# Shift and scale rows of the second layer summed by VectorE, and two small products on different rows of TensorE's array

### Which function is being tuned?

```python
cond = jax.nn.silu(c)[:, None, :]
cond_ctx = jax.nn.silu(c_ctx)
for i in range(DEPTH):
    shift, scale, gate = jnp.split(cond @ ada_w[i] + ada_b[i], 3, axis=-1)
    shift_c, scale_c, gate_c = jnp.split(cond_ctx @ ada_w[i] + ada_b[i], 3, axis=-1)
    h = rmsnorm(x, norm_g[i]) * (1.0 + scale) + shift
    hc = rmsnorm(ctx, norm_g[i]) * (1.0 + scale_c) + shift_c
    ...
    x = x + gate * o
```

```python
w_log = -jax.nn.softplus(-(w0 + jnp.tanh(sh(wd, mu_lora[0])) @ w2)) - 0.5
a = jax.nn.sigmoid(a0 + sh(ad, mu_lora[1]) @ a2)
```

### Which lines change?

The list of rows made on TensorE now leaves out the second layer's shift and scale. The loop has a modulation tile in every second step instead of each, and VectorE does 64 row sums in it, one a unit and two in each unit with b equal to 1. The condition is widened by eight groups of four transposes during the first projections, into X, whose two halves hold the widened condition and the two row buffers; so X, the residual, is loaded a second time afterwards. The weights of the learning rate are rolled by 64 rows on the host, so that the two products of a direction lie on different halves of the array.

```diff
-PE_ROWS = [(layer, c) for layer in range(3) for c in range(8 * (layer == 2), 12)]
+PE_ROWS = [(layer, c) for layer in range(3) for c in range(8 * (layer > 0), 12)]
...
 # TensorE, first projections: four transposes each, after six matmuls of tile t
-            firsts(swa_first, swa_item, 0, 0)
+            firsts(swa_first, swa_item, 0, 0, lambda t: wide_condition(t, 0, "swa") if t < 8 else None)
 # TensorE, loop
-                if n < 64:
-                    mod_tile(8 + n // 4, b)
+                if n < 64 and b % 2 == 1:
+                    m = 2 * h + b // 2
+                    mod_tile(8 + m // 4, m % 4)
...
-                if b == 0 and 0 < n <= 64:
-                    mod_flip(8 + n // 4 - 1)
+                if b == 0 and h > 0 and h % 2 == 0:
+                    mod_flip(8 + h // 2 - 1)
 # TensorE, scan, phase "key"
-                    for m, bank in ((0, b0), (1, b1)):
-                        claim(bank, "lora_read", 2 * q + m)
-                        pe.wait_ge(s_lora, 16 * (j + 1))
-                        pe.wait_ge(*on("lora_tanh", 1))
-                        pe.matmul(ps[:, bank, :], LO[64 * d:64 * d + 64, m, :], flat(LW[64 * d:64 * d + 64, m]), ...)
+                    claim(b0, "lora_read", 2 * q)
+                    claim(b1, "lora_read", 2 * q + 1)
+                    pe.wait_ge(s_lora, 16 * (j + 1))
+                    pe.wait_ge(*on("lora_tanh", 1))
+                    for m, bank in ((0, b0), (1, b1)):
+                        rows = slice(*halves[d ^ m])
+                        pe.matmul(ps[:, bank, :], LO[rows, m, :], flat(LW[rows, m]), ...)
 # ScalarE, first projections
-            firsts(swa_first, swa_item, 0)
+            firsts(swa_first, swa_item, 0, lambda t: condition_wide(t, "swa", lambda i: X[:, i, :]) if t < 8 else None)
 # VectorE
+            rows = row_sums(1, 2 * KT, "swa", rows_in, swa_landed, [XF[:, 0:2048], XF[:, 2048:4096]],
+                            Y[:, 14:16, :].rearrange("p k n -> p (k n)").bitcast(BF16))
...
                     normed(swa_unit(n))
+                    for _ in range(2 if b == 1 else 1):
+                        next(rows, None)
...
             gain(1, "norm_g", KT)
+            dve.wait_ge(s_again, 32)
 # GpSimd's queue
+            pool.wait_ge(*on("h_scaled", KT - 1))
+            for t in range(2 * KT):
+                if t >= 2:
+                    pool.wait_ge(*on("swa_row", t - 2))
+                pool.dma_start(rows_in[t % 2], w_in[order.index(("mod_out1", t))]).then_inc(swa_landed[t % 2], 16)
+            pool.wait_ge(*on("swa_row", 2 * KT - 1))
+            pool.dma_start(X[:, :, 0:T], x_in).then_inc(s_again, 16)
+            pool.dma_start(X[:, :, T:TT], ctx1_in).then_inc(s_again, 16)
```

More of the change, by code:

```diff
@@ L304, in bass_two_blocks @@
         mla_wide = lambda i: X[:, 8 * (i // 4) + 2 * (i % 4):8 * (i // 4) + 2 * (i % 4) + 2, T:TT]
+        s_again = S.sem("x_in_again")
+        swa_landed = [S.sem(f"swa_landed{i}") for i in range(2)]
         row_landed = [S.sem(f"row_landed{i}") for i in range(2)]
@@ L556, in h_in, with firsts @@
                 return lambda k: pe.wait_ge(*on("h_made", KT * layer + k))
-            def firsts(todo, item, v0, h_layer):
+            def firsts(todo, item, v0, h_layer, beside=lambda t: None):
                 old = None
@@ L564, in firsts @@
                     go(work, 6)
+                    beside(t)
                     if old and old[0] != "v":
@@ L827, in scan_phase @@
                 if phase == "key":
+                    claim(b0, "lora_read", 2 * q)
+                    claim(b1, "lora_read", 2 * q + 1)
+                    pe.wait_ge(s_lora, 16 * (j + 1))
+                    pe.wait_ge(*on("lora_tanh", 1))
                     for m, bank in ((0, b0), (1, b1)):
-                        claim(bank, "lora_read", 2 * q + m)
-                        pe.wait_ge(s_lora, 16 * (j + 1))
-                        pe.wait_ge(*on("lora_tanh", 1))
-                        pe.matmul(ps[:, bank, :], LO[64 * d:64 * d + 64, m, :], flat(LW[64 * d:64 * d + 64, m]), start=True, stop=True).then_inc(*up("lora", 2 * q + m))
+                        rows = slice(*halves[d ^ m])
+                        pe.matmul(ps[:, bank, :], LO[rows, m, :], flat(LW[rows, m]), start=True, stop=True).then_inc(*up("lora", 2 * q + m))
                 elif phase == "norm":
@@ L1014, in modulate, with firsts @@
                 ins.then_inc(*up("h_made", n))
-            def firsts(todo, item, v0):
+            def firsts(todo, item, v0, beside=lambda t: None):
                 for t, (kind, i, source, w) in enumerate(todo):
+                    beside(t)
                     if kind != "v":
@@ L1055, in act_program @@
                     gate_tanh(h - 1, ("swa_in", 24 + h - 1), 1, TT)
-                if b == 0 and 0 < n <= 64:
-                    mod_copy(8 + n // 4 - 1)
+                if b == 0 and h > 0 and h % 2 == 0:
+                    mod_copy(8 + h // 2 - 1)
                 if b == 2 and n < 60:
@@ L1386, in gain @@
             def gain(layer, name=None, col=0):
-                if layer == 2:
-                    dve.wait_ge(*on("mla_row", 2 * KT - 1))
+                if layer in (1, 2):
+                    dve.wait_ge(*on(("swa_row", "mla_row")[layer - 1], 2 * KT - 1))
                 elif layer < 3:
@@ L1487, in dve_program @@
                     normed(swa_unit(n))
+                    for _ in range(2 if b == 1 else 1):
+                        next(rows, None)
                 if b == 3 and n < 60:
                     head_turned(i, dst, P)
-                if b == 0 and 0 < n <= 64:
-                    mod_made(8 + n // 4 - 1)
+                if b == 0 and h > 0 and h % 2 == 0:
+                    mod_made(8 + h // 2 - 1)
                 if b == 1 and h > 0:
@@ L1646, in dve_program @@
                 for d in range(2):
-                    lo, hi = 64 * d, 64 * d + 64
+                    lo, hi = halves[d ^ j]
                     u, nb = views(RAW[j], d, lo, hi)
@@ L1908, in bass_two_blocks @@
         pe_program()
-        order = taken + [("mod_out2", t) for t in range(2 * KT)] + [("mod_out3", t) for t in range(48)]
+        order = taken + [("mod_out1", t) for t in range(2 * KT)] + [("mod_out2", t) for t in range(2 * KT)] + [("mod_out3", t) for t in range(48)]
         sp_program()
@@ L1945, in sources @@
         w[f"mod{layer}"] = mod_tiles(i[("ada_w", "mod_w_2")[layer // 2]][layer % 2], np)
+    w["ev_in"][33] = np.roll(w["ev_in"][33].reshape(P, KT, P), 64, 2).reshape(P, D)
     for b, name in enumerate(("ada_w", "mod_w_2")):
@@ L1978, in vectors @@
     v["sink"] = np.broadcast_to(np.asarray(i["swa_sink"]).reshape(1, 16), (P, 16))
-    v["mu_lora"] = np.stack([i["rw_mu_lora_2"][0][:, j].reshape(P) for j in range(2)], 1)
+    v["mu_lora"] = np.stack([np.roll(i["rw_mu_lora_2"][0][:, j].reshape(P), 64 * j) for j in range(2)], 1)
     rows = [i["rw_mu_rkv_2"][0][d, j] for d in range(2) for j in range(3)]
@@ L1989, in lay_out @@
     con, cnt = constants()
-    lora = np.stack([i[n][0].reshape(P, 8, P).transpose(1, 0, 2) for n in ("rw_w2_2", "rw_a2_2")], 2)
+    lora = np.stack([np.roll(i[n][0].reshape(P, 8, P).transpose(1, 0, 2), 64 * m, 1) for m, n in enumerate(("rw_w2_2", "rw_a2_2"))], 2)
     tokens = lambda a: np.ascontiguousarray(a[0].T.reshape(KT, P, T).transpose(1, 0, 2))
```

### What does the profiler show before the change?

One profiled execution on the slowest core, in us unless ns is written; L12 is line 12 of the kernel. 1 busy time (PEld: TensorE's weight loads), 2 busy tenths in 40 slices (PEclk: granted clock), 3 DMA queues, 4 the chain that ended last, 5 costly groups with the idle time before them and its releaser, 6 DMA issues.

```text
span 4091.0 us, 62093 instructions
## 1 busy us (share of the span) xinstructions
PE 3823.0 (93%) x26512; PEld 2178.4 (53%) x26512; DVE 1673.2 (41%) x4131; ACT 784.4 (19%) x1796; POOL 161.5 (4%) x244
## 2 busy tenths in 40 slices
PE   6999999999989999899898999999998899899997
PEld 2444444444446666674345555555555544368886
DVE  1123333320125666318865645554556411323322
ACT  1212222210022222210002222222222100412211
POOL 0000000000000000000001101110110000000000
PEclk7999999999999999899999999999997899999998
DMA  9223333332223555445660001000100112123332
GB/s 373 112 103 154 155 154 154 155 154 72 82 98 140 190 204 187 163 187 216 246 246 26 34 33 34 34 34 33 34 34 22 63 72 82 34 95 109 114 118 89
DMA packets 76272, 474.53 MB, mean 116 GB/s; under 512 B 7136, under 2 KB 16352, under 8 KB 24800
## 3 DMA queue, kind: packets, MB, share of 16 engines
q1 hardware_dynamic: 50400, 366.34, 24.1%
q0 software_dynamic: 15616, 83.89, 5.6%
q10 hardware_dynamic: 9984, 20.32, 1.4%
HBM read 464.23 MB, written 6.29 MB: 115 GB/s over the span
## 4 chain that ended last, share of the span: by engine, by line
PE 85%; DVE 7%; DMA 3%; ACT 2%; issue 2%; ACTq 0%; DVEq 0%
PE ps L482 56%; PE ps L800 9%; PE ps L531 3%; PE ps L497 3%; PE ps L545 3%; DMA X<-w_in 2%; PE ps L538 1%; DMA ring<-w_in 1%; PE ps L832 1%; DVE PR L1626 1%; ACT H L1012 1%; PE ps L705 1%; PE ps L682 1%; PE ps L684 1%; PE ps L690 1%
## 5 line engine op out<-in xcount | busy, mean ns | idle before, releaser
L482 PE MATMUL ps<-H,ring 128*128 128x512 f32 (+1 forms) x4896 | 1944.3, 537 | 57.0 <-ACT H L1012 30.4
L482 PEld LDWEIGHTS ps<-H,ring 128*128 128x128 f32 x4896 | 896.3, 193 | 727.9 <-issue 605.4
L482 PE MATMUL ps<-Y,ring 128*128 128x256 f32 (+1 forms) x2048 | 665.7, 488 | 0.0
L482 PEld LDWEIGHTS ps<-Y,ring 128*128 128x128 f32 x2048 | 391.6, 191 | 272.2 <-issue 245.2
L1499 DVE SCALAR_TENSOR_TENSOR X<-ps,MOD,X 128x256 f32<-128x256 f32 x96 | 43.5, 481 | 576.0 <-PE ps L482 576.0
L800 PEld LDWEIGHTS ps<-X 64*64 64x64 f32 x4864 | 122.7, 138 | 148.7 <-issue 103.9
L800 PE MATMUL ps<-X 64*64 64x64 f32 x4864 | 152.0, 228 | 28.6 <-issue 20.3
L497 PE MATMUL ps<-ring,SC 128*32 128x512 f32 x896 | 133.6, 677 | 36.7 <-DVE SC L1463 20.7
L974 ACT COPY PT<-ps 128x512 f32<-128x512 f32 (+1 forms) x128 | 68.2, 533 | 322.5 <-PE ps L538 322.5
L1352 DVE TENSOR_REDUCE ST<-ps 128x1 f32<-128x512 f32 (+1 forms) x96 | 57.7, 601 | 153.9 <-PE ps L531 152.0
L545 PEld LDWEIGHTS ps<-PT,VA 128*128 128x128 f32 x640 | 85.2, 192 | 24.2 <-issue 21.5
(11 more groups left out here) (331 smaller groups left out, 4265.0 us busy)
## 6 DMA issues: line engine op xcount, KB each, us to landing
ring<-w_in SPq DMA_DIRECT2D x349, 1024.0 KB, 4.8
X<-w_in POOLq DMA_DIRECT2D x48, 1024.0 KB, 5.1
H<-w_in POOLq DMA_DIRECT2D x32, 1024.0 KB, 8.8
X<-ctx_in ACTq DMA_DIRECT2D x2, 2048.0 KB, 29.6
residual_spill<-X ACTq DMA_DIRECT2D x1, 4096.0 KB, 15.9
X<-residual_spill ACTq DMA_DIRECT2D x1, 4096.0 KB, 12.1
X<-x_in ACTq DMA_DIRECT2D x1, 2048.0 KB, 23.6
out<-X ACTq DMA_DIRECT2D x1, 2048.0 KB, 7.9
```

The costliest lines, as they stand in the source:

```text
L482: ins = pe.matmul(ps[0:m, bank, 0:w], wt[:, k * P:k * P + m], rhs(k), start=k == 0, stop=k == KT - 1)
```

### How long did it take before?

| | before |
|---|---|
| median of 3 runs, us | 4086.4 (4086.08 to 4087.51) |
| the profiled execution: its time, us | 4092.49 |
| the profiled execution: its span, us | 4091.0 |
| granted TensorE clock, mean | 0.96 |
| TensorE matmul, busy us (share) | 3823.0 (93%) |
| VectorE, busy us (share) | 1673.2 (41%) |
| ScalarE, busy us (share) | 784.4 (19%) |
| GpSimd, busy us (share) | 161.5 (4%) |
| DMA moved | 474.53 MB, mean 116 GB/s |
| chain that ended last | PE 85%, DVE 7%, DMA 3%, ACT 2%, issue 2% |

### Did it help?

The kernel now needs 1.4% less time.

The changed kernel took 4030.1 us (median of 4 runs, 4025.49 to 4032.32) against 4086.24 us for the kernel before (4 runs, 4085.26 to 4087.51). The ratio is 0.9862, with a 95% interval of 0.9847 to 0.9878: about 56 us faster. The prediction was 4044 us, and the measured time lies at the lower edge of its range.

The account below looks back on a forecast made before the run. The prediction took TensorE to bound the kernel at both changed places. From 4086 us it took 33 us net for the first attention (38 saved, at most 5 added) and 9 for the products: 4044 us, range 4030 to 4058.

Parts of the forecast that it names:

- The main cause: First attention's loop and the scan's products: TensorE bounds both, so work leaving its order saves 33 and 9 us.
- flips: First attention's loop: 8 of 16 leave TensorE, counted at 0.8 us each.
- VectorE would hide the sums: First attention's loop: 64 sums of 2.35 us each on VectorE, with no wait of TensorE expected.
- The feared case: First attention's loop: sums delay VectorE's maxima and so TensorE, 150 us against 42 gained, about 4194 us; chance of slower 0.02.
- The term that failed most: Scan, 16 pairs of rate and decay products: about 0.86 us saved each, 14 us in all, counted as 9.
- other waits of the scan: Scan: part of the 14 us from the pairs will be lost to them, so 9 us are counted.
- The working of the halves side by side: Scan: if halves of the array work side by side, a pair of products saves about 0.86 us.
- The tiles: First attention's loop: 32 of 64 modulation tiles leave TensorE at 1.00 us each; with the flips 38 us.
- The added transposes: Projections before the first attention's loop: eight groups of four transposes added, costing at most 5 us.

Follow-up runs that it names:

- the second set of runs: The kernel before, unchanged, run again beside the three experiment kernels on one chip: 4080.95 us (median of 8 runs, 4076.74 to 4094.47).

### Why the prediction named the cause but counted too little

**The main cause was right: TensorE bounds both places, and what left its order there is what the kernel gained.** 42 us were forecast, 33 of them from the attention and 9 from the products, and 56 were measured. Of 64 modulation tiles (four matmuls on column groups of the array) in the first attention's loop 32 are gone, and of 16 flips (small matmuls that turn their rows into columns) eight; the loop fell from 645.4 to 601.2 us. The two low-rank products of a direction, a pair, now run at the same time on two halves of the array; the scan's 16 pairs fell from 43.2 to 24.7 us. With the products put back on the same rows the kernel was 31 us faster than before (ratio 0.9923), and with the products' change alone 22 us (0.9947); the whole change was 56 us (0.9862).

**That VectorE would hide the sums was right.** It took on 64 sums of 2.35 us, 150 us of work, and TensorE's waits in the loop did not grow (6.2 us before, 5.1 after). With the sums cut to 64 of 2048 elements VectorE was 130 us less busy in the loop, and the time was the same: ratio 0.9866 against 0.9862. The feared case, maxima held back by sums until TensorE waits, did not come, although VectorE's idle stretch in the step with two sums went from 5.59 to 0.93 us.

**The term that failed most: the products, counted with 9 us, were worth about 22** (interval 14 to 30, with their change alone). The prediction took 0.86 us for a pair, 14 us in all, and cut that by a third for other waits of the scan. Both were wrong, in the same direction. First, 0.86 us holds at the full clock (1.92 to 1.06 us), but seven of the 16 pairs before ran at half the clock, 1.2 GHz, where a pair saves 1.70 us (3.71 to 2.01). The trace of the kernel before hinted at it, with a longest pass of the products of 1217 ns beside a smallest of 587, and the prediction did not use it. These pairs come right behind a phase in which TensorE waits for ScalarE (0.55, 1.45 and 0.55 us in the 6 us before one of them), and the granted clock falls there to 0.50. The Trainium skill, "TensorE: Matmul & The Clock Gate", part 1, says that the clock is gated by how busy the engine has lately been; the fall behind idle time here agrees. It does not fall each time: before the change one pair behind the same three waits ran at the full clock.

Second, little was lost to other waits (1.40 us at the last pair): the pairs gave 18.5 us in the traces, and the scan became 25 us shorter. What it gave beyond the pairs stands right behind them, in dense work that ran at the lower clock too. From the start of a lower-clock pair to the start of the 21st matmul record behind it were 8.00 us before, on average, and 5.22 after, so 2.8 us and not 1.70. Over the 16 pairs these stretches gave 24.2 us. How many pairs meet the lower clock differs from run to run: two traces with the products on the same rows, with seven and five such pairs, differ by 8.4 us in the scan, 8.0 of them in these stretches.

**The working of the halves side by side was right.** The Trainium skill, "TensorEngine Tiling (Array Packing)", section "Key Properties", says that different tiles can load and multiply in parallel. The trace agrees: two products of 64 rows each took 1.06 us, where they took 1.92 us one behind the other.

**The tiles were counted a little short.** The forecast took 38 us from the loop and got 44. A tile was counted from its start to that of the next work, 1.00 us, but the step became 1.08 or 1.15 us shorter without it, since the work around it follows more closely; flips cost 0.81 us, as counted. That makes 42 us, and 1.1 us less of waits in the loop come on top. The Trainium skill, "TensorEngine Tiling (Array Packing)", section "Key Properties", says that a change of tiling mode drains the engine; the 0.08 to 0.15 us around a tile would fit, but no run here isolates it. The added transposes cost 3.5 us, where at most 5 were counted. So attention and projections gave 39 us in the trace, where 33 were forecast.

**What stays open.** The pooling stage, ahead of the scan, took 292.2 and 292.3 us in the two traces with the attention's 64 tiles, and 296.3, 296.6 and 293.0 us in the three with 32. VectorE waits there for weight rows, 20.6 + 12.7 = 33 us before the change and 28.6 + 12.4 = 41 after it. Whether the change causes this was not tried. It may be one reason why the new attention is worth 31 us in time (interval 22 to 41) and 39 us in its own stages.

### What carries over to other kernels?

Where one engine is busy without gaps, price what leaves it by the shortening of the whole step, not by the instruction's own row, and look for another engine's idle stretch that is long enough for the work, step by step. Two products with 64 rows of contraction each should lie on different halves of the array, even if an operand must be rolled on the host to get there. Work that stands right behind a wait of TensorE may run at half the clock; there it costs twice, and taking it away gives twice or, with the slow work behind it, more (a pair 1.70 us instead of 0.86, with that work 2.8).

### What did the hardware show that was not expected?

- The lower clock and its stretch: a pair of products took 1.92 us at a granted clock of 1.00 and 3.71 us at 0.50. Around one such pair the lower clock lasted about 10 us before the change and about 7 after, so that of the dense work behind it only a part was slow (3.03 us instead of 3.78 for the same four passes). It is so in every trace: at the ten lower-clock pairs with dense work behind them in the two traces with the products on the same rows the stretch lasted about 10 us, and at the 17 in the three traces with the products on different halves at most 7. What sets its end was not tried.
- The largest difference between traces of the same work is in the scan. Five traces agree within 0.7 us in each kind of attention loop, and within 0.5 us from there to the fourth layer's sums; two traces with the products on the same rows differ by 8.4 us in the scan (1126.8 and 1118.4), with seven and five pairs at the lower clock; they differ also in the order of the waits before a pair. The kernel before spread over 18 us in the second set of runs (4076.74 to 4094.47); in which stage was not traced.
